# A streaming encoder layer on one core: GpSimd in place of VectorE multiplies the state space input matrices by the step powers

## The chip, the cores and the metric

The kernel runs on one core of a Trainium2 chip. The metric is the device time of one execution in microseconds (us). The kernel is written instruction by instruction: each engine (TensorE, VectorE, ScalarE, GpSimd, and SyncE, which only issues transfers) runs its own list in order, and semaphores tie the lists together.

## The reference, cut to what matters

One layer over 256 prompt tokens and 64 sample tokens: norm, one input projection (2048 to 4096 columns: state space input u, q, k, v), differential attention, a diagonal complex state space model (S5), an output projection, then a product-key expert block. The change touches the preparation of the S5 part, which depends on weights alone:

```python
dt = exp(log_dt)[:, None]
abar_r = exp(dt * ar) * cos(dt * ai);  abar_i = exp(dt * ar) * sin(dt * ai)
bbar_r = coef_r[..., None] * br - coef_i[..., None] * bi     # 64 groups x 64 states x 16 inputs
bbar_i = coef_r[..., None] * bi + coef_i[..., None] * br
bu_r = einsum('blgp,gnp->blgn', u, bbar_r)                   # bu_i alike
h = associative_scan(h[t] = abar * h[t-1] + bu[t])
y = einsum('blgn,gpn->blgp', h_r, c_re) - einsum('blgn,gpn->blgp', h_i, c_im) + d_skip * u
```

The kernel does the scan in chunks of 8 steps. For that it needs, for each step j of a chunk, the input matrix times the power of abar that carries the input to the end of the chunk: WX = abar^(7-j) * bbar, complex, for j = 0 to 7.

## The kernel before, in words

**The weight stream.** All weights pass through a ring of four slots of 128x2048 elements. Each slot holds four pieces of 128x512; the pieces of the front (input projection, GLU, output projection) are counted by p. For each piece ScalarE writes the high part (line 502, a copy rounded to fp32r), VectorE subtracts it from the ring to get the low part (`front_low(p)`, line 863, w_parts<-ring,w_parts), and TensorE multiplies with both. There are four buffers of parts, so ScalarE and VectorE can be at most some three pieces ahead of TensorE: ScalarE's piece p waits for `w_used` of p - 3, VectorE's for ScalarE's, TensorE's for `f_lo` of p + 1. SyncE's load of a ring slot waits for the low parts of the slot's last content.

**The order by hand.** Every engine's list for the front is one loop over p, and all other work stands at fixed p within it. On VectorE, from p = 20 on:

- `inputs_out(0, k)` at p = 20 to 23, and `inputs_out(1, ...)` at 34 and 35, two columns each: u from PSUM, four instructions for each k, the last a product with two inputs in SBUF (128x64)
- `input_matrices` at p = 22: bbar, by six chained operations of 512 elements
- `weighted_inputs(w)` after the low part of p = 24, 27, ... 45, for w = 0 to 7: WX[w % 2] for 8 of 32 group pairs, two products into WX and `tmp_wx` and their sum or difference, each of 8 x 8 x 16 = 1024 elements in each of 128 partitions, waited for one after another
- `output_blocks` at p = 29 and 31, `lambda_out` at 32, `direct_terms` at 37, `own_products` at 47 and 54, `segment_powers` at 49, then the state recurrence from p = 68 on

VectorE's helper `tt` (line 863) records every tensor_tensor, so all its sums and products show one line.

**Who uses WX.** TensorE's `own_kernels` (lines 1546, 1547) at p = 36 to 51, two group pairs at each p; at every eighth pair it waits for two more of the eight `wx`: 2 at p = 36, 4 at 40, 6 at 44, 8 at 48. Then `state_matrices` (line 1555) at p = 48 to 63 turns WX, and `segment_powers` writes over the place of bbar and of tmp_wx.

**GpSimd.** Its list: seven loads of S5 weights, squares of x for the norm (lines 431, 433), two memsets of c_bd; then it waits for `wt_tr` 16 (p = 63), clears `Tm`, and from the states on makes half of the output powers (`ca_parts`, lines 452 to 455: products of 4 x 8 x 16 = 512 elements with the same sort of broadcasts). Much later it makes low parts (line 473) and gathers expert rows.

**The pieces' lengths.** Up to p = 31 TensorE does 12 matmuls a piece (`input_columns`, lines 1499 to 1501), from p = 32 on 8 of 512 columns (`token_rows`, 1516 to 1522).

Of the kernel before, what the change touches and what calls it, by code (L numbers as in the profile page):

```python
# [12 lines left out]
ALU = mybir.AluOpType  # L13
# [3 lines left out]
P = 128  # L17
# [10 lines left out]
SSM_P, GROUPS, SSM_N = 16, 64, 64  # L28
GP = GROUPS // 2
STEP = 8  # L30
# [55 lines left out]
def build(nc, io):  # L86
# [5 lines left out]
    def sem(name):  # L92
        return ctx.enter_context(nc.semaphore(name))

    with ctx:
# [32 lines left out]
        def spread(ap, *shape):  # L128

            return ap.broadcast_to(list(shape))  # L130
# [22 lines left out]
        WX = [at(5120, GP, 128), at(9216, GP, 128)]  # L153
        tmp_wx = at(13312, 8, 128)
# [4 lines left out]
        PWR, PWI = at(20480, 9, GP), at(20768, 9, GP)  # L159
        bbar = [at(21056, 512), at(21568, 512)]  # L160
# [81 lines left out]
        def b_block(s):  # L242
            return a_block(s) + SECS[s]
# [4 lines left out]
        def bank(b, n=COLS):  # L248
# [2 lines left out]

        names = """consts g1 x0 x1 x2 x3 x_hi1 x_lo1 sq1 ones ss1 rb rbs rbt rtr rst s5in
            slot0 slot1 slot2 slot3 w_hi f_lo w_lo v_lo w_used
            u_out u_sv ug cbx in_out in_fold lam_e lam s5dt s5exp s5sin wx cbd k7mm k7o tm_mm tm tz
            wt_tr wt f_mm fs hp hc h_out ca cb y_mm y_gl y_sv0 y_sv1 y_in0 y_in1
            qsq hvar hstd q_ok k_ok qk_tr qkT v_out k_out cache zeros
            s_mm s_mx s_exp w_ready w_tr wT pv o_out ovar ostd o_ok o_tr o_hi o_lo
# [4 lines left out]
        S = {n: sem(n) for n in names}  # L262
# [56 lines left out]

        def ca_cols(ap):  # L320
            return ap.rearrange("p g (j n) -> p g j n", j=STEP)

        def ca_parts(x):

# [98 lines left out]
        @block.gpsimd  # L423
        def _(pool):
            for dst, src in S5IN:
                pool.dma_start(dst, src).then_inc(S["s5in"], 16)
            pool.memset(ones1, 1.0).then_inc(S["ones"], 1)
            for j in range(4):
                two = [slice(4 * j + 2 * k, 4 * j + 2 * k + 2) for k in range(2)]
                pool.wait_ge(S[f"x{j}"], 16)  # L430
                pool.tensor_tensor(sq1[:, 4 * j:4 * j + 4, :], x_raw[:, 4 * j:4 * j + 4, :], x_raw[:, 4 * j:4 * j + 4, :], ALU.mult).then_inc(S["sq1"], 1)
                pool.wait_ge(S["sq1"], 2 * j + 1)
                pool.tensor_tensor(sq1[:, two[0], :], sq1[:, two[0], :], sq1[:, two[1], :], ALU.add).then_inc(S["sq1"], 1)

            for k in range(2):
                pool.memset(c_bd[k], 0.0).then_inc(S["cbx"], 1)

            pool.wait_ge(S["wt_tr"], 16)
            pool.memset(Tm, 0.0).then_inc(S["tz"], 1)
            pool.wait_ge(S["tz"], 1)  # L440
            pool.wait_ge(S["k7o"], 3)
            pool.tensor_copy(Tm[:, :, P - SSM_P:], k7.rearrange("p (g n) -> p g n", g=GROUPS)).then_inc(S["tz"], 1)

            pool.wait_ge(S["hp"], 1)
            pool.dma_start(io["states"][:, 0, :], HP[:, SEGS - 2, SEG, :]).then_inc(S["h_out"], 16)
            pool.dma_start(io["states"][:, 1, :], HP[:, SEGS - 1, SEG, :]).then_inc(S["h_out"], 16)
            pool.wait_ge(S["hc"], 1)
            for x in range(8):
                rr, ri, cre, cim, ncim = ca_parts(x)
                if x >= 2:  # L450
                    pool.wait_ge(S["y_mm"], x - 1)
                pool.tensor_tensor(ca_cols(CA[x % 2][1]), rr, ncim, ALU.mult).then_inc(S["cb"], 1)
                pool.tensor_tensor(ca_cols(tmp_ca[1]), ri, cre, ALU.mult).then_inc(S["cb"], 1)
                pool.wait_ge(S["cb"], 3 * x + 2)
                pool.tensor_tensor(CA[x % 2][1], CA[x % 2][1], tmp_ca[1], ALU.subtract).then_inc(S["cb"], 1)
                pool.wait_ge(S["cb"], 3 * x + 3)

            pool.wait_ge(S["ca"], 8)
            pool.wait_ge(S["k_ok"], NT)
            pool.wait_ge(S["y_sv0"], 16 * STEP)  # L460
            pool.dma_start(yT[:, 0:4, :], io["y_tmp"].rearrange("(b p) t -> p b t", p=P)[:, 0:4, :]).then_inc(S["y_in0"], 16)
            pool.wait_ge(S["y_sv1"], 16 * STEP)
            pool.dma_start(yT[:, 4:8, :], io["y_tmp"].rearrange("(b p) t -> p b t", p=P)[:, 4:8, :]).then_inc(S["y_in1"], 16)
            pool.wait_ge(S["o_ok"], NT)
            pool.memset(ones2, 1.0).then_inc(S["ones"], 1)

            def low_parts(first, end):

                with pool.Fori(0, (end - first) // SLOTS) as i:
                    for k in range(SLOTS):  # L470
                        for q in range(4):
                            pool.wait_ge(S["w_hi"], i * (4 * SLOTS) + (4 * (first + k) + q + 1))
                            pool.tensor_tensor(w_parts[:, q, 1, :], ring[:, k, 512 * q:512 * (q + 1)], w_parts[:, q, 0, :].bitcast(F32),  # L473
                                               ALU.subtract).then_inc(S["w_lo"], 1)

            low_parts(B_PQ, B_DVE)

            pool.wait_ge(S["sid"], 64)
            pool.wait_ge(S["x_sv"], 16)
            pool.dma_start(acc, io["x_tmp"][:, :, 0:TP]).then_inc(S["acc_in"], 16)  # L480
            pool.wait_ge(S["xs_sv"], 16)
            for half in range(2):
                pool.dma_start(xs[64 * half:64 * half + 64, :], io["xs_tmp"]).then_inc(S["xs_in"], 16)
            pool.wait_ge(S["gs_mm"], TP // 4)
            for g in range(2 * PICKED):
                b, k = g % 3, g % PICKED
                if g >= 3:
                    pool.wait_ge(S["row_used"], g - 2)
                table = io["peer_u_rows"] if g < PICKED else io["peer_v"].rearrange("k p n -> (k p) n")
                pool.indirect_dma_start(rows[b], None, table, bass.IndirectOffsetOnAxis(ap=ids[:, k:k + 1], axis=0)).then_inc(S[f"gr{b}"], 16)  # L490
# [368 lines left out]
        def _(dve):  # L859
            chain = Chain(dve, "dve")  # L860

            def tt(out, a, b, op):
                return dve.tensor_tensor(out, a, b, op)  # L863
# [22 lines left out]
            four = (P, 8, STEP, SSM_P)  # L886

            def grp(ap):
                return ap.rearrange("p (g n) -> p g n", g=GP)

            def per_channel(ap):
                return spread(ap.unsqueeze(2), P, GP, SSM_P)
# [71 lines left out]
            def input_matrices():  # L964
                chain(dve.tensor_scalar(nci, bcin[:, 3, :], -1.0, None, ALU.mult))
                times(grp(bbar[0]), grp(bbar[1]), per_channel(cr), per_channel(ci), grp(bcin[:, 0, :]), grp(bcin[:, 1, :]), grp(tmp_small))

            def weighted_inputs(w):

                ri, g8 = w % 2, slice(8 * (w // 2), 8 * (w // 2) + 8)  # L970
                qr, qi = (spread(a[:, 1:9, g8].rearrange("p j g -> p g j").unsqueeze(3), *four) for a in (PWR, PWI))
                br, bi = (spread(grp(a)[:, g8].unsqueeze(2), *four) for a in bbar)
                x, y, op = (br, bi, ALU.subtract) if ri == 0 else (bi, br, ALU.add)
                dst = WX[ri][:, g8, :]
                chain.add(tt(ca_cols(dst), qr, x, ALU.mult))
                chain(tt(ca_cols(tmp_wx), qi, y, ALU.mult))
                tt(dst, dst, tmp_wx, op).then_inc(S["wx"], 1)
                dve.wait_ge(S["wx"], w + 1)

            def output_blocks(k):  # L980
                for par in range(2):
# [45 lines left out]
                tt(k7[:, 512 * i:512 * i + 512], bank(4 + i), k7[:, 512 * i:512 * i + 512], ALU.add).then_inc(S["k7o"], 1)  # L1027

            def segment_powers():
                chain.add(dve.tensor_copy(pw_r[:, 0, :], a8r[:, 0:GP]))  # L1030
                chain(dve.tensor_copy(pw_i[:, 0, :], a8n[:, GP:]))
                for k in (1, 2, 4):
                    by = (spread(pw_r[:, k - 1:k, :], P, k, GP), spread(pw_i[:, k - 1:k, :], P, k, GP))
                    times(pw_r[:, k:2 * k, :], pw_i[:, k:2 * k, :], pw_r[:, 0:k, :], pw_i[:, 0:k, :], *by, pw_t[:, 0:k, :])
                chain.add(dve.tensor_copy(AR[:, :, 0:GP], pw_r))
                chain.add(dve.tensor_copy(AR[:, :, GP:], pw_r))
                chain.add(dve.tensor_scalar(AN[:, :, 0:GP], pw_i, -1.0, None, ALU.mult))
                chain(dve.tensor_copy(AN[:, :, GP:], pw_i))
# [153 lines left out]
            for p in range(4 * B_PQ):  # L1192
# [36 lines left out]
                    lambdas()  # L1229
                if p == 32:  # L1230
                    lambda_out()
                if 24 <= p < 48 and p % 3 == 0:
                    weighted_inputs((p - 24) // 3)
                if p in (29, 31):
                    dve.wait_ge(S["cbx"], 2)
                    output_blocks((p - 29) // 2)
# [4 lines left out]
                if p == 49:  # L1241
                    segment_powers()
# [22 lines left out]
                for kind in range(2):  # L1265
                    n, late = divmod(p - Q_NORM[kind], 3)
# [113 lines left out]
            for e in range(TP // 8):  # L1380
                eight = slice(8 * e, 8 * e + 8)
# [65 lines left out]
            for s in range(SECTIONS):  # L1447
# [14 lines left out]
                for k in range(SECS[s]):  # L1462
                    j = b_block(s) + k
# [12 lines left out]
                    if s == 2 and k == 25:  # L1476
                        y, old = rows[0][0:T_SAMPLE, :], rows[1][0:T_SAMPLE, :]
# [514 lines left out]
```

## Time and profile before

| | us |
|---|---|
| median of 3 runs | 2296.26 |
| lowest, highest | 2295.03, 2297.24 |
| the profiled execution | 2292.85 |
| its span, first to last instruction | 2291.0 |
| mean granted TensorE clock | 0.991 of full |

| engine | busy us | share of the span |
|---|---|---|
| TensorE matmul | 2211.3 | 97% |
| TensorE weight load | 1995.1 | 87% |
| VectorE | 1679.4 | 73% |
| ScalarE | 1092.2 | 48% |
| GpSimd | 577.9 | 25% |

Times in the views are microseconds from the start of the span. PE is the matmul side of TensorE and PEld its weight loads, DVE is VectorE, ACT ScalarE, POOL GpSimd. An instruction's time runs from its start to its end with its write; on one engine the next may start before it ends. All tiles of the front lie in one tensor, `experts`, and so show that name; statistics lie in `small`. The share of busy time is a mean over stages that differ much; the page's slices show GpSimd with nothing to do in most of the first twelve fortieths. Line numbers are those of the kernel before.

### The profile page before, as it was taken

To read this page: it belongs to the slowest core of one execution; us is meant where nothing else is said; L and a number is where in the kernel's file an instruction comes from. 1 tells how busy PE (TensorE), PEld (TensorE's weight loads), DVE (VectorE), ACT (ScalarE), POOL (GpSimd) and SP (SyncE) were. 2 spreads that over 40 slices of the span, in tenths; PEclk is the share of its full clock that TensorE was granted. 3 is DMA by queue.
4 is the path that set the end of the run, shared out by engine and by line. 5 is a ranking of instruction groups with operands and counts; after the bars stand their busy time and mean duration, and the time that the engine had idled before them with its cause. 6 is when DMAs were issued, how large, how long until landed. Compare 5 with 4: busy or idle time off the path is not lost.

```text
span 2291.0 us, 37337 instructions
## 1 busy us (share of the span) xinstructions
PE 2211.3 (97%) x14125; PEld 1995.1 (87%) x14125; DVE 1679.4 (73%) x2869; ACT 1092.2 (48%) x1999; POOL 577.9 (25%) x440
## 2 busy tenths in 40 slices
PE   7899999899999989999999999999999999999998
PEld 7785788778899989999988889999988888999887
DVE  8957873565374791889388898777679998778866
ACT  4234335554344545554545554444455554445554
POOL 4001320000066899457511111111101111111100
PEclk9999999999999999999999999999999999999999
DMA  6542226323343444676788898888779988888964
GB/s 230 124 116 76 83 76 198 132 74 111 149 160 133 163 157 170 204 240 219 250 352 352 353 362 312 312 329 309 297 261 357 362 351 338 311 328 309 348 216 163
DMA packets 126535, 537.58 MB, mean 235 GB/s; under 512 B 27648, under 2 KB 61872, under 8 KB 65680
## 3 DMA queue, kind: packets, MB, share of 16 engines
q1 hardware_dynamic: 61888, 358.62, 44.1%
q0 software_dynamic: 19888, 139.85, 14.8%
q10 hardware_dynamic: 44640, 37.56, 5.3%
q8 instruction: 71, 1.16, 0.2%
q14 instruction: 48, 0.39, 0.1%
HBM read 507.02 MB, written 28.38 MB: 234 GB/s over the span
## 4 chain that ended last, share of the span: by engine, by line
PE 61%; issue 19%; POOL 12%; DVE 6%; ACT 1%; DMA 0%; POOLq 0%; ACTq 0%; DVEq 0%
POOL w_parts L473 12%; PE psum L1865 10%; PE psum L1867 10%; PE psum L1866 10%; PE psum L1492 7%; PE psum L1493 7%; PE psum L1494 7%; DVE experts L863 3%; PE psum L1516 2%; DVE w_parts L863 1%; PE psum L1518 1%; PE psum L1517 1%; PE psum L1601 1%; PE psum L1600 1%; PE psum L1602 1%
## 5 line engine op out<-in xcount | busy, mean ns | idle before, releaser
L502 ACT ACTIVATE w_parts<-ring 128x512 fp32r<-128x512 f32 x1296 | 817.5, 632 | 1019.4 <-PE psum L1494 504.7
L863 DVE TENSOR_TENSOR w_parts<-ring,w_parts 128x512 fp32r<-128x512 f32 x1040 | 711.6, 696 | 425.2 <-ACT w_parts L502 420.7
L1492 PE MATMUL psum<-x_parts,w_parts 128*128 128x256 f32 (+1 forms) x2624 | 774.7, 295 | 30.2 <-POOL w_parts L473 13.6
L1493 PE MATMUL psum<-x_parts,w_parts 128*128 128x256 f32 (+1 forms) x2624 | 760.2, 290 | 0.0
L1494 PE MATMUL psum<-x_parts,w_parts 128*128 128x256 f32 (+1 forms) x2624 | 760.2, 290 | 0.0
L1492 PEld LDWEIGHTS psum<-x_parts,w_parts 128*128 128x128 f32 x2624 | 503.5, 192 | 40.4 <-issue 17.5
L1493 PEld LDWEIGHTS psum<-x_parts,w_parts 128*128 128x128 f32 x2624 | 504.1, 192 | 0.7
L1494 PEld LDWEIGHTS psum<-x_parts,w_parts 128*128 128x128 f32 x2624 | 503.7, 192 | 0.0
L473 POOL TENSOR_TENSOR w_parts<-ring,w_parts 128x512 fp32r<-128x512 f32 x256 | 358.9, 1416 | 207.1 <-ACT w_parts L502 201.7
L1865 PE MATMUL psum<-w_parts,h_parts 128*128 128x512 f32 x1024 | 398.7, 389 | 3.2 <-DVE h_parts L863 2.5
L1866 PE MATMUL psum<-w_parts,h_parts 128*128 128x512 f32 x1024 | 398.4, 389 | 0.0
L1867 PE MATMUL psum<-w_parts,h_parts 128*128 128x512 f32 x1024 | 398.4, 389 | 0.0
L1865 PEld LDWEIGHTS psum<-w_parts,h_parts 128*128 128x128 f32 x1024 | 192.2, 188 | 43.3 <-DVE w_parts L863 2.9
L1867 PEld LDWEIGHTS psum<-w_parts,h_parts 128*128 128x128 f32 x1024 | 192.2, 188 | 40.1
L1866 PEld LDWEIGHTS psum<-w_parts,h_parts 128*128 128x128 f32 x1024 | 192.2, 188 | 39.8
L863 DVE TENSOR_TENSOR experts<-experts 128x256 f32<-128x256 f32 (+10 forms) x329 | 196.2, 607 | 8.2 <-ACT experts L631 2.9
L490 POOL DMA_INDIRECT experts<-in_peer_v,experts x64 | 74.1, 1158 | 462.1 <-DVE experts L1431 377.7
L490 POOL DMA_INDIRECT experts<-in_peer_u_rows,experts x64 | 73.4, 1147 | 426.9 <-DVE experts L1426 426.0
L1431 DVE SCALAR_TENSOR_TENSOR experts<-experts 128x2048 f32<-128x2048 f32 x63 | 147.8, 2346 | 0.0
L1426 DVE SCALAR_TENSOR_TENSOR experts<-experts 128x2048 f32<-128x2048 f32 x64 | 146.3, 2286 | 0.0
L863 DVE TENSOR_TENSOR experts<-psum,experts 128x1024 f32<-128x1024 f32 (+4 forms) x130 | 107.3, 866 | 13.6 <-PE psum L1494 12.4
L1516 PE MATMUL psum<-w_parts,x_parts 128*128 128x512 f32 x192 | 84.8, 442 | 9.8 <-DVE w_parts L863 9.1
(223 smaller groups left out, 1993.7 us busy)
## 6 DMA issues: line engine op xcount, KB each, us to landing
ring<-in_peer_u SPq DMA_DIRECT2D x128, 1024.0 KB, 4.9
ring<-in_peer_v SPq DMA_DIRECT2D x128, 1024.0 KB, 5.0
ring<-in_w_in SPq DMA_DIRECT2D x32, 1024.0 KB, 5.4
ring<-in_w_out SPq DMA_DIRECT2D x16, 1024.0 KB, 4.8
ring<-in_w_pq SPq DMA_DIRECT2D x16, 1024.0 KB, 4.8
g_tmp<-experts ACTq DMA_DIRECT2D x16, 1024.0 KB, 5.9
experts<-g_tmp ACTq DMA_DIRECT2D x16, 1024.0 KB, 8.2
experts<-in_xT SPq DMA_DIRECT2D x8, 640.0 KB, 9.0
```

Of the source, the lines that this page charges most:

```text
L473: pool.tensor_tensor(w_parts[:, q, 1, :], ring[:, k, 512 * q:512 * (q + 1)], w_parts[:, q, 0, :].bitcast(F32), ALU.subtract).then_inc(S["w ...
L490: pool.indirect_dma_start(rows[b], None, table, bass.IndirectOffsetOnAxis(ap=ids[:, k:k + 1], axis=0)).then_inc(S[f"gr{b}"], 16)
L502: act.activation(w_parts[:, q, 0, :], ring[:, b % SLOTS, 512 * q:512 * (q + 1)], ACT.Copy).then_inc(S["w_hi"], 1)
L863: return dve.tensor_tensor(out, a, b, op)
L1426: dve.scalar_tensor_tensor(row, row, 1.0, xs, ALU.mult, ALU.mult, accum_out=dots[:, k:k + 1]).then_inc(S["row_used"], 1)
L1431: dve.scalar_tensor_tensor(accs, row, coef[:, k:k + 1], accs, ALU.mult, ALU.add).then_inc(S["row_used"], 1)
L1492: pe.matmul(out, w_parts[:, q, 0, c], moving(0), start=start, stop=False)
L1493: pe.matmul(out, w_parts[:, q, 0, c], moving(1), start=False, stop=False)
L1494: return pe.matmul(out, w_parts[:, q, 1, c], moving(0), start=False, stop=stop)
L1865: pe.matmul(out, high, w_parts[:, q, 0, :], start=first, stop=False)
L1866: pe.matmul(out, high, w_parts[:, q, 1, :], start=False, stop=False)
L1867: ins = pe.matmul(out, low, w_parts[:, q, 0, :], start=False, stop=last)
```

## The change

GpSimd makes the eight `weighted_inputs` steps. The function moves from VectorE's list, where it stood at p = 24 to 45, to GpSimd's, behind the memsets of c_bd. VectorE signals `bbar` at the end of input_matrices, and GpSimd waits for it once; within a step it waits for its own two products (`wxp`), and after it for the result (`wx`). Instructions, operands and their shapes stay as they were. `segment_powers` gets a wait for all eight `wx`, since it writes where GpSimd still reads and writes.

```diff
         names = ...
-            u_out u_sv ug cbx in_out in_fold lam_e lam s5dt s5exp s5sin wx cbd k7mm k7o tm_mm tm tz
+            u_out u_sv ug cbx in_out in_fold lam_e lam s5dt s5exp s5sin bbar wxp wx cbd k7mm k7o tm_mm tm tz
+        def input_parts(g8):
+
+            eight = (P, 8, STEP, SSM_P)
+            powers = [spread(a[:, 1:9, g8].rearrange("p j g -> p g j").unsqueeze(3), *eight) for a in (PWR, PWI)]
+            return (*powers, *(spread(a.rearrange("p (g n) -> p g n", g=GP)[:, g8].unsqueeze(2), *eight) for a in bbar))
 # GpSimd
             for k in range(2):
                 pool.memset(c_bd[k], 0.0).then_inc(S["cbx"], 1)
+
+            pool.wait_ge(S["bbar"], 1)
+            for w in range(8):
+                ri, g8 = w % 2, slice(8 * (w // 2), 8 * (w // 2) + 8)
+                qr, qi, br, bi = input_parts(g8)
+                x, y, op = (br, bi, ALU.subtract) if ri == 0 else (bi, br, ALU.add)
+                dst = WX[ri][:, g8, :]
+                pool.tensor_tensor(ca_cols(dst), qr, x, ALU.mult).then_inc(S["wxp"], 1)
+                pool.tensor_tensor(ca_cols(tmp_wx), qi, y, ALU.mult).then_inc(S["wxp"], 1)
+                pool.wait_ge(S["wxp"], 2 * w + 2)
+                pool.tensor_tensor(dst, dst, tmp_wx, op).then_inc(S["wx"], 1)
+                pool.wait_ge(S["wx"], w + 1)
 # VectorE
             def input_matrices():
...
+                dve.sem_inc(S["bbar"], 1)
-
-            def weighted_inputs(w):
-
-                ri, g8 = w % 2, slice(8 * (w // 2), 8 * (w // 2) + 8)
-                qr, qi = (spread(a[:, 1:9, g8].rearrange("p j g -> p g j").unsqueeze(3), *four) for a in (PWR, PWI))
-                br, bi = (spread(grp(a)[:, g8].unsqueeze(2), *four) for a in bbar)
-                x, y, op = (br, bi, ALU.subtract) if ri == 0 else (bi, br, ALU.add)
-                dst = WX[ri][:, g8, :]
-                chain.add(tt(ca_cols(dst), qr, x, ALU.mult))
-                chain(tt(ca_cols(tmp_wx), qi, y, ALU.mult))
-                tt(dst, dst, tmp_wx, op).then_inc(S["wx"], 1)
-                dve.wait_ge(S["wx"], w + 1)
             def segment_powers():
+                dve.wait_ge(S["wx"], 8)
...
-                if 24 <= p < 48 and p % 3 == 0:
-                    weighted_inputs((p - 24) // 3)
```

## Rows read from the trace of the kernel before

**Rows 1.** The page: busy us, share of the span and instructions of each engine.

```profile
PE 2211.3 (97%) x14125; PEld 1995.1 (87%) x14125; DVE 1679.4 (73%) x2869; ACT 1092.2 (48%) x1999; POOL 577.9 (25%) x440
```

**Rows 2.** Busy us of each engine in a stretch (from:to, length), granted clock, DMA.

```profile
71.00:80.00 9.00, 9.00 (x51) 9.00 (x50) 8.90 (x10) 3.88 (x6) 0.00 (x0) 0.77 0.81 268
...
99.00:110.00 11.00, 8.92 (x51) 7.43 (x50) 10.86 (x13) 2.52 (x4) 0.00 (x0) 1.00 1.05 195
```

**Rows 3.** VectorE grouped by form, 67.6 to 100.05 us: busy us, mean ns, idle.

```profile
L863 DVE TENSOR_TENSOR experts<-experts 128x1024 f32<-128x1024 f32 x13 | 15.5, 1221 | 0.1
...
L863 DVE TENSOR_TENSOR w_parts<-ring,w_parts 128x512 fp32r<-128x512 f32 x14 | 9.4, 689 | 0.5
...
L863 DVE TENSOR_TENSOR experts<-experts 128x64 f32<-128x64 f32 x6 | 1.7, 286 | 0.2
...
L983 DVE COPY experts<-experts 64x512 f32<-64x512 f32 x4 | 1.7, 418 | 0.1
...
L921 DVE TENSOR_SCALAR small<-small 128x1 f32<-128x1 f32 x1 | 0.2, 154 | 0.0
```

**Rows 4.** Timeline of TensorE: start us, length us, instruction, idle before and releaser.

```profile
87.47 0.45 PE L1499 MATMUL psum<-x_parts,w_parts 128*128 128x384 f32 x1 [0.94 <-DVE w_parts L863]
...
89.34 0.39 PE L1516 MATMUL psum<-w_parts,x_parts 128*128 128x512 f32 x1
...
91.18 0.39 PE L1516 MATMUL psum<-w_parts,x_parts 128*128 128x512 f32 x1
...
100.13 0.50 PE L1516 MATMUL psum<-w_parts,x_parts 128*128 128x512 f32 x1 [0.76 <-DVE w_parts L863]
...
104.38 0.50 PE L1516 MATMUL psum<-w_parts,x_parts 128*128 128x512 f32 x1 [1.32 <-DVE w_parts L863]
...
107.14 0.48 PE L1516 MATMUL psum<-w_parts,x_parts 128*128 128x512 f32 x1
```

**Rows 5.** Timelines: end of input_matrices (VectorE), and GpSimd's next work.

```profile
66.93 0.69 DVE L863 TENSOR_TENSOR experts<-experts 128x512 f32<-128x512 f32 x1
...
184.87 6.94 POOL L439 MEMSET experts<- 128x8192 f32 x1 [157.84 <-PE psum L1555]
```

**Rows 6.** GpSimd alone: timeline, and line 473 (ns min/median/max).

```profile
254.66 1.11 POOL L452 TENSOR_TENSOR experts<-experts 128x512 f32<-128x512 f32 x1 [17.10 <-PE psum L1602]
...
255.73 1.17 POOL L453 TENSOR_TENSOR experts<-experts 128x512 f32<-128x512 f32 x1
...
L473 POOL TENSOR_TENSOR w_parts<-ring,w_parts x256: 1266/1296/3379, 616.2 to 1111.8; 128x512 fp32r<-128x512 f32 x128
```

**Rows 7.** Timelines of GpSimd and VectorE where both work.

```profile
228.17 1.48 POOL L452 TENSOR_TENSOR experts<-experts 128x512 f32<-128x512 f32 x1 [11.39 <-DVE experts L1078]
...
229.62 1.55 POOL L453 TENSOR_TENSOR experts<-experts 128x512 f32<-128x512 f32 x1
...
231.25 1.60 POOL L455 TENSOR_TENSOR experts<-experts 128x512 f32<-128x512 f32 x1
...
232.92 1.43 POOL L452 TENSOR_TENSOR experts<-experts 128x512 f32<-128x512 f32 x1
...
228.60 1.60 DVE L863 TENSOR_TENSOR experts<-experts 128x512 f32<-128x512 f32 x1
...
233.43 1.47 DVE L863 TENSOR_TENSOR w_parts<-ring,w_parts 128x512 fp32r<-128x512 f32 x1
...
10.61 2.36 POOL L431 TENSOR_TENSOR experts<-experts 128x1280 f32<-128x1280 f32 x1 [1.10 <-DMA experts<-in_xT]
...
10.72 2.81 DVE L863 TENSOR_TENSOR w_parts<-ring,w_parts 128x512 fp32r<-128x512 f32 x1
```

**Rows 8.** Timeline of VectorE: small and one-input instructions.

```profile
191.53 0.34 DVE L1052 COPY experts<-small 128x64 f32<-128x64 f32 x1
...
212.18 0.19 DVE L1067 COPY experts<-experts 128x64 f32<-128x64 f32 x1
...
317.05 0.25 DVE L1106 RECIPROCAL small<-small 128x16 f32<-128x16 f32 x1
```

## The prediction

> **What bounds the kernel now.** I read the page's busy shares first: TensorE 97%, VectorE 73%, GpSimd 25% [rows 1]. By these GpSimd has room. But they are means over the whole span, so the next view was the busy time by stretches, over the first 140 us where the moved work lies. There VectorE is busy 8.90 of 9 us and 10.86 of 11 us, and TensorE has gaps (8.92 of 11 us between 99 and 110) [rows 2]. The grouped instructions say what fills VectorE: between 67.6 and 100.05 us 13 of the 24 products of 128x1024 elements (15.5 us), and the other 12 rows (one straddles the cut) follow until 122.3; beside them 14 low parts (line 863, w_parts<-ring, one for each piece p of the weight stream), which TensorE waits for one by one [rows 3]. TensorE's timeline shows those waits: its pieces p = 31 and 36 and 37 start at 87.47, 100.13 and 104.38 us, each after a low part [rows 4]. From p = 36 each piece has the small products own_kernels with it and takes 2.76 us (104.38 to 107.14), which is more than VectorE needs, so from 107 us on TensorE sets the pace. So VectorE bounds the stretch from 67 to 104 us only. I call "the front" the time at which piece p = 37 starts, 104.38 us; what it moves by moves everything behind it, since TensorE is then busy without such gaps.
>
> **What goes.** VectorE loses 24 instructions of 1.22 us, issued about 1.14 apart: 3.6 us for each of 8 calls, 29 us in all. Only the calls w = 0 to 3, ahead of the low part of p = 36, and w = 4 between those of 36 and 37 lie on the front. If nothing else changed, TensorE would run from p = 31 on without gaps. p = 31 waited 0.94 us, so it could start near 86.4; it and the next four pieces take 1.87 and 4 times 1.84 us (87.47, 89.34, 91.18), p = 36 takes 2.8: p = 37 would start near 98.5, not at 104.38 [rows 4]. The most that the removal can bring is 6 us, not 29: the rest of VectorE's 29 us is covered by TensorE's own work.
>
> **What comes, and the wait that comes with it.** GpSimd makes the same 24 operations of 1024 elements. It starts when input_matrices is done, 66.93 + 0.69 = 67.6 us [rows 5]. Its queue is free: it sits idle for 157.84 us until its memset at 184.87 us [rows 5], so nothing waits behind the added waits on bbar, wxp and wx. The price of one is not in the trace, but the same form at half the size is: ca_parts builds the same kind of broadcasts (powers repeated along n, matrices along j) for 4 groups in place of 8. Undisturbed such products take 1.11 and 1.17 us, and a plain difference of 512 elements 1.27 to 1.30 [rows 6], a trio of 3.57 us. Disturbed, a trio takes 232.92 - 228.17 = 4.75 us [rows 7].
>
> **The two engines hold each other up.** This is the main term. At 228.17 us GpSimd starts a product; VectorE's product of 512 elements, started at 228.60, lasts 1.60 us, and a low part at 233.43 lasts 1.47 in place of the 0.69 of [rows 3]; GpSimd's, in turn, last 1.48 to 1.60 in place of 1.1 to 1.3 [rows 6, 7]. The starts show strict turns: VectorE's ends follow GpSimd's ends by some 0.5 us, one for one. The longer GpSimd's instruction, the longer the hold: behind one of 1280 elements that lasts 2.36 us a low part takes 2.81 [rows 7]. So while GpSimd works without pause, VectorE gets through one instruction with two SBUF inputs for each GpSimd instruction, whatever its own size.
>
> The period at 1024 elements: the disturbed trio of 4.75 us plus the extra elements. Doubling all of a trio's own time adds 3.57 (8.3 us); by the step from 1.29 us at 512 to 2.36 at 1280 elements, 1.4 ns each, it adds only 2.1 (6.9 us). That 1280 row reads one tensor twice, so I go nearer to the upper end: 7.8 us a trio, 2.6 us a turn. Eight trios take 62.4 us (55 to 66), and GpSimd is done at 130.1 us (123 to 134).
>
> Which VectorE instructions need a turn? From input_matrices to the low part of p = 36 inclusive: 14 low parts (p = 23 to 36), the 6 products of 128x64 that end inputs_out, 4 copies of output_blocks, 2 tiny ones of lambda_out; 26 [rows 3]. Those that read PSUM have one SBUF input; I let them go free, as the reciprocal at 317.05 us did, 0.25 us long in the middle of a GpSimd product [rows 8]. The copies I count: a copy at 191.53 us took 0.34 us and ended just behind GpSimd's memset (184.87 + 6.94), where the like one at 212.18 took 0.19 [rows 5, 8]. The Trainium skill, "SBUF — State Buffer", section "Who interferes with whom", says that VectorE and GpSimd share one port pair under an exclusive lock, that two SBUF inputs take it against a GpSimd instruction that reads SBUF, and that copies in a two-port mode take it too; the trace agrees for the products, with the one row above for copies. Were copies and the one-input half of lambda_out free, 5 turns would fall out and the sum would be some 8 to 10 us smaller.
>
> The 24 turns end at 130.1 us with the first product of the last pair in inputs_out. Two of the 26 are left, and they run undisturbed: 0.3 for the product's own end, 1.1 for the next block of inputs_out, 0.6 for the low part: 132.1. TensorE's p = 36 then starts at 132.2 where it started at 100.13, and p = 37, whose low part is ready at once since no product stands before it, 2.8 us later: 135.0 against 104.38, or 30.6 us later. The wx waits of own_kernels cost nothing then, for GpSimd has finished all eight; nor does the new wait in segment_powers (p = 49). The stage behind is TensorE's, so the slack of VectorE there gives nothing back.
>
> **TensorE's clock.** Between 100 and 132 us it would do 7 pieces of 1.84 us, 13 of 32. In this trace the granted clock was 0.77 of full over 71 to 80 us, part of it at the lower level of 1.2 GHz, after a wait for the same low parts [rows 2, 4]. The same low level at the restart costs half its length: I take 1.7 us, 0 to 5.
>
> **Sum:** 30.6 + 1.7 = 32.3 us. The profiled execution took 2292.85 us, so 2325.2 on its terms; it lay 3.4 us under the median of 2296.26, and 2328.6 stands against the median. I say 2328.
>
> **Rivals.**
> A (faster). VectorE isn't held at 1024 elements with these broadcasts, or GpSimd alone yields. Place: VectorE's order from p = 23 to 36. The removed work ahead of p = 36 is 4 times 3.6 = 14.6 us, so the balance for VectorE lies at a mean hold of 0.56 us for each of 26 instructions; rows 7 show 0.8 and 1.0 behind 512 elements and 2.1 behind 1280. Full gain 6 us, less up to 1.7 us for the last wx (67.6 + 62.4 = 130.0 against p = 48 near 128.4): 2290 to 2292. Against it: every overlap in rows 7.
> B. The small and one-input instructions go free (21 turns in place of 26) and a turn is 2.3 us: the low part of p = 36 comes at 67.6 + 21 x 2.3 + 1.4 = 117.3, p = 37 at 120.2, and direct_terms takes one more turn: 17 us, 2313.
> C. Larger turns: 8.3 us a trio and several low-clock stretches: 34.8 + 5 = 40 us, 2336.
> D. The delay is there but is absorbed later, for instance by transfers that TensorE now waits for. The ring's loads wait for low parts themselves and move with them: little for it; 2294 to 2300.
>
> **How the numbers follow.** The forecast with C has 0.76 (2318 to 2340), B 0.15 (2310 to 2318), A 0.06, D 0.03. The range 2310 to 2340 takes in the bounds of the turn, of the turns' number and of the clock. Within 0.2% (4.6 us) is about what a measurement of this kernel can't tell from no change. Faster 0.06, same 0.03, slower 0.91.
>
> **What would show it.** GpSimd: 24 products between 67.7 and about 130 us, 2.3 to 2.9 us each, back to back. VectorE: low parts in that stretch of 2 to 3 us in place of 0.69, one for each GpSimd product. TensorE: p = 37 near 135 us, gaps of 1 to 6 us before it, all ended by low parts, and none by wx; the stages behind unchanged in length. Wrong would be low parts of 0.7 us beside running GpSimd products, GpSimd products much longer than 3 us, or TensorE waiting for GpSimd in own_kernels.

## The result, and the profile after

| | before | changed |
|---|---|---|
| median us | 2296.44 (4 runs) | 2321.2 (4 runs) |
| lowest, highest | 2295.03, 2297.24 | 2317.29, 2322.35 |
| the profiled execution | 2292.85 | 2317.29 |
| its span | 2291.0 | 2315.5 |
| mean granted TensorE clock | 0.991 | 0.986 |

The ratio is 1.0104, with a 95% interval of 1.009 to 1.0118: the changed kernel is 24.8 us slower. 2328 was forecast, in a range of 2310 to 2340.

The view that tells the story is that of VectorE's instructions grouped by form (columns: count | busy us, mean ns | idle us), here from GpSimd's start to the start of piece p = 36. It answers to [rows 3]. `tt` is line 881 now, the copies of output_blocks 990.

```profile
L881 DVE TENSOR_TENSOR w_parts<-ring,w_parts 128x512 fp32r<-128x512 f32 x15 | 34.5, 2341 | 0.3
...
L990 DVE COPY experts<-experts 64x512 f32<-64x512 f32 x4 | 9.1, 2287 | 0.1
...
L881 DVE TENSOR_TENSOR experts<-experts 128x64 f32<-128x64 f32 x6 | 7.5, 1245 | 0.2
...
L881 DVE TENSOR_TENSOR experts<-psum,experts 128x256 f32<-128x256 f32 x6 | 3.9, 652 | 0.2 <-DVE experts L881 0.2
...
L881 DVE TENSOR_TENSOR small<-small 128x1 f32<-128x1 f32 x1 | 2.0, 1982 | 0.0
...
L939 DVE TENSOR_SCALAR small<-small 128x1 f32<-128x1 f32 x1 | 0.2, 154 | 0.0
```

Two rows of the same view of the kernel before, 67.6 to 100.05 us, stand for its products with one input from PSUM and for its product of one element:

```profile
L863 DVE TENSOR_TENSOR experts<-psum,experts 128x256 f32<-128x256 f32 x6 | 3.9, 655 | 0.0
...
L863 DVE TENSOR_TENSOR small<-small 128x1 f32<-128x1 f32 x1 | 0.2, 153 | 0.0
```

The 15 low parts are those of p = 23 to 37. A low part took 689 ns and takes 2341; a copy of 418 ns takes 2287; the products of 64 elements, 286 ns before, take 1245; the product of a single element takes 1982 ns where it took 153. What has one input from PSUM (652 ns, before 655) is as it was. VectorE has 29 us of work less and yet is busy for longer than before: the page gives it 1691.3 us, before 1679.4.

GpSimd's timeline (start us, length us), which has no row before but the idle one of [rows 5]: its first two products, the first product of three later trios, its last instruction, and the memset that follows:

```profile
67.76 2.02 POOL L450 TENSOR_TENSOR experts<-experts 128x1024 f32<-128x1024 f32 x1 [40.72 <-DVEq L985]
...
69.74 2.01 POOL L451 TENSOR_TENSOR experts<-experts 128x1024 f32<-128x1024 f32 x1
...
74.60 2.51 POOL L450 TENSOR_TENSOR experts<-experts 128x1024 f32<-128x1024 f32 x1
...
82.44 2.37 POOL L450 TENSOR_TENSOR experts<-experts 128x1024 f32<-128x1024 f32 x1
...
118.93 2.03 POOL L450 TENSOR_TENSOR experts<-experts 128x1024 f32<-128x1024 f32 x1
...
123.01 2.70 POOL L453 TENSOR_TENSOR experts<-experts 128x1024 f32<-128x1024 f32 x1
...
208.46 6.95 POOL L457 MEMSET experts<- 128x8192 f32 x1 [82.75 <-PE psum L1561]
```

The first two products are held up by nothing and take 2.02 and 2.01 us. The 24 instructions take from 67.76 to 125.71 us, 7.24 us a trio in the mean: the trio at 74.60 us, beside low parts that follow each other without a break, takes 7.84 us, the last one, from 118.93 us, 6.78.

TensorE's timeline, the pieces p = 30, 32, 35 and 36, and then p = 37, which answers to the last rows of [rows 4]:

```profile
94.99 0.69 PE L1505 MATMUL psum<-x_parts,w_parts 128*128 128x384 f32 x1 [5.10 <-DVE w_parts L881]
...
104.88 0.80 PE L1522 MATMUL psum<-w_parts,x_parts 128*128 128x512 f32 x1 [4.01 <-DVE w_parts L881]
...
116.64 0.50 PE L1522 MATMUL psum<-w_parts,x_parts 128*128 128x512 f32 x1 [1.56 <-DVE w_parts L881]
...
123.53 0.80 PE L1522 MATMUL psum<-w_parts,x_parts 128*128 128x512 f32 x1 [4.78 <-DVE w_parts L881]
...
127.86 0.48 PE L1522 MATMUL psum<-w_parts,x_parts 128*128 128x512 f32 x1
```

All of its waits in the stretch end at a low part ("<-DVE w_parts L881"); none ends at GpSimd. p = 37 starts at 127.86 us, 23.5 us later than the 104.38 of [rows 4]. The same shift stands further on: GpSimd's memset of Tm starts at 208.46 us, 23.6 us later than in [rows 5], so nothing is made up in between. The span grew by 24.5 us; the 0.9 us that are left are less than the 2.2 us by which executions of the kernel before differ.

Busy time by stretches (columns as in [rows 2]) shows who had room:

```profile
90.00:99.00 9.00, 4.01 (x15) 4.01 (x16) 8.82 (x5) 0.96 (x2) 8.77 (x5) 0.66 0.02 7
...
99.00:110.00 11.00, 6.35 (x21) 4.72 (x21) 10.75 (x7) 1.50 (x3) 10.77 (x6) 0.66 0.23 90
...
118.00:126.00 8.00, 3.22 (x10) 2.27 (x9) 7.93 (x7) 0.63 (x1) 7.55 (x4) 0.85 0.59 216
```

Between 90 and 110 us VectorE and GpSimd are both "busy" nearly all the time, TensorE 10.4 of 20 us, and its granted clock falls to 0.66. Most of VectorE's busy time there is waiting inside its instructions: a low part takes 2.3 us where it took 0.69.

### The profile page after: what moved, and what is told of

Read it like the earlier page. It is cut to its first block, busy times and chain, and to the rows that moved or that the text cites. A ratio compares the mean times of both kernels' runs of the same rounds, so it can differ in the third digit from the quotient of the medians.

```text
span 2315.5 us, 37330 instructions
## 1 busy us (share of the span) xinstructions
PE 2219.3 (96%) x14125; PEld 2000.3 (86%) x14125; DVE 1691.3 (73%) x2845; ACT 1093.3 (47%) x1999; POOL 635.1 (27%) x464
## 3 DMA queue, kind: packets, MB, share of 16 engines
q0 software_dynamic: 19888, 139.85, 14.6%
## 4 chain that ended last, share of the span: by engine, by line
PE 62%; issue 19%; POOL 12%; DVE 6%; ACT 0%; DMA 0%; POOLq 0%; ACTq 0%; DVEq 0%
POOL w_parts L491 12%; PE psum L1871 10%; PE psum L1872 10%; PE psum L1873 10%; PE psum L1498 7%; PE psum L1499 7%; PE psum L1500 7%; DVE experts L881 2%; DVE w_parts L881 2%; PE psum L1522 2%; PE psum L1524 1%; PE psum L1523 1%; PE psum L1607 1%; PE psum L1527 1%; PE psum L1528 1%
## 5 line engine op out<-in xcount | busy, mean ns | idle before, releaser
L881 DVE TENSOR_TENSOR w_parts<-ring,w_parts 128x512 fp32r<-128x512 f32 x1040 | 734.0, 718 | 437.1 <-ACT w_parts L520 432.8
L881 DVE TENSOR_TENSOR experts<-experts 128x256 f32<-128x256 f32 (+8 forms) x305 | 174.3, 580 | 8.0 <-ACT experts L649 2.9
L1432 DVE SCALAR_TENSOR_TENSOR experts<-experts 128x2048 f32<-128x2048 f32 x64 | 146.3, 2287 | 0.0
L881 DVE TENSOR_TENSOR experts<-psum,experts 128x1024 f32<-128x1024 f32 (+4 forms) x130 | 107.3, 866 | 13.8 <-PE psum L1500 12.4
```

The costliest lines, as they stand in the source:

```text
L1432: dve.scalar_tensor_tensor(row, row, 1.0, xs, ALU.mult, ALU.mult, accum_out=dots[:, k:k + 1]).then_inc(S["row_used"], 1)
```

## The experiments

The theory after the result was that of the prediction: an instruction of VectorE with two inputs in SBUF (or a copy) takes turns with GpSimd's instructions that read SBUF, each turn lasts about as long as one GpSimd instruction, and it costs time only up to the low part of p = 36, while VectorE sets the pace. The rivals: GpSimd's activity as such disturbs VectorE; TensorE waits for the matrices; the holds cost wherever they stand; what counts is GpSimd's total work. All kernels were timed against the kernel before; its median in the first four experiments was 2296.74 us and in the last three 2296.69.

### e1_memset: GpSimd busy without a pause, but reading nothing

```diff
-                pool.tensor_tensor(ca_cols(dst), qr, x, ALU.mult).then_inc(S["wxp"], 1)
-                pool.tensor_tensor(ca_cols(tmp_wx), qi, y, ALU.mult).then_inc(S["wxp"], 1)
-                pool.wait_ge(S["wxp"], 2 * w + 2)
-                pool.tensor_tensor(dst, dst, tmp_wx, op).then_inc(S["wx"], 1)
+                for n, part in enumerate((dst, tmp_wx, dst, tmp_wx, dst)):
+                    pool.memset(part, 0.01).then_inc(S["wxp"], 1)
+                    pool.wait_ge(S["wxp"], 5 * w + n + 1)
+                pool.memset(dst, 0.01).then_inc(S["wx"], 1)
```

> The changed kernel, but GpSimd's 24 operations that read are replaced by 48 memsets of 1024 elements (the products of matrices and powers are left out, WX holds a constant), so that GpSimd is busy from 67.8 to about 113 us but reads nothing. Theory (VectorE's instructions with two inputs in SBUF take turns with GpSimd's instructions that read SBUF, and the low parts up to p = 36 set the pace): low parts stay at 0.69 us, only the four copies of output_blocks are held, by up to 0.95 us each, p = 37 starts at 98.5 to 101 us, the time is 2290 to 2294 us. Rival 1 (GpSimd's occupancy as such, its semaphore traffic, or any access of its to SBUF holds VectorE up): low parts of 1.5 us and more, p = 37 above 110 us, 2303 us or more. Rival 2 (TensorE waits for the matrices, not for low parts): p = 37 stays near 128 less what the earlier wx give, and the waits end at GpSimd.

Measured: 2290.64 us, ratio 0.9973 (0.9964 to 0.9983). The kernel leaves the products out, and WX holds a constant. GpSimd works from 67.65 to 116.83 us, 49 us against 58 in the changed kernel, and without a pause beside all low parts up to that of p = 37. These are timeline rows of GpSimd and VectorE, the row of line 990 (ns min/median/max), and the start of p = 37 on TensorE:

```profile
73.70 5.00 POOL L451 MEMSET experts<- 128x1024 f32 x5
...
73.92 0.69 DVE L881 TENSOR_TENSOR w_parts<-ring,w_parts 128x512 fp32r<-128x512 f32 x1 [1.38 <-ACT w_parts L520]
...
79.77 5.67 POOL L451 MEMSET experts<- 128x1024 f32 x5
...
79.60 1.59 DVE L990 COPY experts<-experts 64x512 f32<-64x512 f32 x2
...
L990 DVE COPY experts<-experts x4: 412/984/1143, 79.6 to 83.4; 64x512 f32<-64x512 f32 x4
...
97.92 0.48 PE L1522 MATMUL psum<-w_parts,x_parts 128*128 128x512 f32 x1
```

The low parts beside running memsets take 0.69 us. So what holds the low parts up isn't GpSimd's activity, nor its semaphores, nor its writes. The four copies of output_blocks are the exception: 984 ns in the median and 1143 at most, where the kernel before has 418. TensorE has no wait for a low part or for GpSimd from 69.65 to 150 us, and p = 37 starts at 97.92 us, near the 98.5 us which the prediction gave for the removal alone. The time, 2290.64 us, lies in the range of the theory and 12 us under that of the first rival.

The Trainium skill states this split ("SBUF — State Buffer", "Who interferes with whom"): against a GpSimd instruction that only writes, two-input instructions don't contend and copies in a two-port mode do. The trace agrees: low parts take 0.69 us as before, copies 0.98 in place of 0.42. That these copies run in a two-port mode no row says.

### e3_halves: the same elements in twice as many instructions

```diff
...
+                for h in (slice(0, 4), slice(4, 8)):
+                    pool.tensor_tensor(ca_cols(dst)[:, h], qr[:, h], x[:, h], ALU.mult).then_inc(S["wxp"], 1)
+                    pool.tensor_tensor(ca_cols(tmp_wx)[:, h], qi[:, h], y[:, h], ALU.mult).then_inc(S["wxp"], 1)
...
+                pool.tensor_tensor(dst[:, 0:4], dst[:, 0:4], tmp_wx[:, 0:4], op).then_inc(S["wxp"], 1)
+                pool.tensor_tensor(dst[:, 4:8], dst[:, 4:8], tmp_wx[:, 4:8], op).then_inc(S["wx"], 1)
...
```

> The changed kernel with each of GpSimd's operations split into two of 512 elements: the same elements, twice the instructions, and by the rows at 512 elements more GpSimd time in all (48 turns of about 1.5 us, 72 us, against 58). Theory (one VectorE instruction for each GpSimd instruction, so the number of turns up to p = 36 stays at 23 to 26 and each gets shorter): low parts of 1.5 to 1.9 us, p = 36 near 108 and p = 37 near 111 us where the changed kernel has 123.5 and 127.9; GpSimd is done near 139 us, just ahead of its last reader; time 2302 to 2308 us. Rival (what counts is GpSimd's work in total, or a share of bandwidth): p = 37 at 127 us or later, 2321 us or more.

Measured: 2303.21 us, ratio 1.0026 (1.0017 to 1.0036). GpSimd works longer than in the changed kernel (to 136.98 against 125.71 us), and yet 18 of the 24.8 us are gone: not the total work but the length of one instruction counts. These are timeline rows of VectorE and GpSimd, of TensorE (p = 36 and 37, and the wait at 143.85 us) and of VectorE again, and a row of busy time by stretches:

```profile
96.50 0.29 DVE L884 TENSOR_TENSOR experts<-experts 128x64 f32<-128x64 f32 x1
...
96.52 1.18 POOL L451 TENSOR_TENSOR experts<-experts 128x512 f32<-128x512 f32 x1
...
102.53 0.50 PE L1525 MATMUL psum<-w_parts,x_parts 128*128 128x512 f32 x1 [0.97 <-DVE w_parts L884]
...
105.31 0.48 PE L1525 MATMUL psum<-w_parts,x_parts 128*128 128x512 f32 x1
...
143.85 0.62 PE L1525 MATMUL psum<-w_parts,x_parts 128*128 128x512 f32 x1 [2.14 <-DVE w_parts L884]
...
137.00 0.18 DVE L1041 COPY experts<-small 128x32 f32<-128x32 f32 x1 [5.74 <-POOL experts L455]
...
142.00:150.00 8.00, 6.15 (x39) 5.20 (x40) 4.19 (x10) 1.29 (x3) 0.00 (x0) 0.79 0.37 133
```

The low part of p = 36 comes behind GpSimd's 24th instruction here and behind its 23rd in the changed kernel, but GpSimd's instructions start 1.43 us apart in place of 2.42 up to there: the number of turns stayed, their length fell.

The time was within what I had written, but by luck: two errors cancel. p = 36 and 37 start at 102.5 and 105.3 us, not at 108 and 111: between 95 and 102 us four of the 64-element products took 0.28 to 0.38 us. They came at or shortly before the change from one GpSimd instruction to the next (96.50 against 96.52 us) and were hardly held. And a loss stands where I expected none: VectorE's new wait for all eight wx in segment_powers (line 1041) held it for 5.74 us, TensorE then lacked the low part at 143.85 us (2.14 us), and its clock was 0.79 in the stretch around it.

### e2_late and e6_behind: the holds where TensorE sets the pace

In both VectorE makes w = 0 to 3 at their old places and GpSimd w = 4 to 7; they differ in what releases it.

```diff
 # both, parts of the edit
...
+                if p in (24, 27, 30, 33):
+                    weighted_inputs((p - 24) // 3)
...
-            for w in range(8):
+            for w in range(4, 8):
...
 # e2_late
+                if p == 36:
+                    dve.sem_inc(S["bbar"], 1)
 # e6_behind
-            pool.wait_ge(S["bbar"], 1)
+            pool.wait_ge(S["f_lo"], 37)
...
-                if p == 37:
+                if p == 33:
                     direct_terms()
```

> VectorE makes the steps w = 0 to 3 at their old places, GpSimd w = 4 to 7, released after the low part of p = 36, where TensorE sets the pace with pieces of 2.72 us. Theory (a hold costs only where VectorE sets the pace): low parts of 2.0 to 2.6 us beside GpSimd from 100 to 129 us, but a turn of about 2.45 us fits into a piece; p = 37 starts near 103 us (w = 4 is gone from the front), direct_terms takes a turn of its own and may cost one wait of 2 to 3 us behind it; time 2294 to 2300 us. Rival (each hold costs time wherever it stands): 12 turns of 1.8 us, 2315 us or more.

Measured: 2298.11 us, ratio 1.001 (1.000 to 1.002). The timelines of GpSimd, VectorE and TensorE show that one turn came where it shouldn't:

```profile
99.33 2.02 POOL L450 TENSOR_TENSOR experts<-experts 128x1024 f32<-128x1024 f32 x1 [72.33 <-DVEq L1254]
...
99.36 4.98 DVE L881 TENSOR_TENSOR w_parts<-ring,w_parts 128x512 fp32r<-128x512 f32 x2
...
107.57 17.87 DVE L881 TENSOR_TENSOR w_parts<-ring,w_parts 128x512 fp32r<-128x512 f32 x7
...
101.96 0.80 PE L1537 MATMUL psum<-w_parts,x_parts 128*128 128x512 f32 x1 [2.61 <-DVE w_parts L881]
...
110.13 0.50 PE L1537 MATMUL psum<-w_parts,x_parts 128*128 128x512 f32 x1 [1.11 <-DVE w_parts L881]
```

The increment stands behind the low part of p = 36 in VectorE's list, but as it hangs on no instruction, it didn't wait for that low part to finish. GpSimd started at 99.33 us, 0.03 us ahead of the low part of p = 36, and held it: p = 36 starts at 101.96 in place of 100.13 us, and p = 37 at 106.13, 3 us later than expected. And direct_terms took a turn of its own (3.38 us against 1.22), which p = 38 waited for (1.11 us). Of the seven low parts from 107.57 us on, 2.55 us each, the first is the one that p = 38 waited for; the other six cost TensorE nothing.

> As e2_late (GpSimd makes w = 4 to 7 only), but GpSimd waits until the low part of p = 36 is written, and direct_terms stands at p = 33. Theory: turns of 2.45 us in pieces of 2.72 us cost nothing, w = 4 is gone from between the low parts of 36 and 37; p = 36 starts at 101 us (direct_terms stands ahead of it now, 1.1 us) and p = 37 2.8 us later, at 103.5 to 104, no waits for low parts behind it; time 2295 to 2297 us, the same as before or 1 us less. Rival (even there the holds cost): waits for low parts of 1 us and more behind p = 37, 2300 us or more.

Measured: 2297.1 us, ratio 1.0001 (0.9992 to 1.001).

```profile
100.41 26.79 DVE L881 TENSOR_TENSOR w_parts<-ring,w_parts 128x512 fp32r<-128x512 f32 x12
...
101.14 0.50 PE L1535 MATMUL psum<-w_parts,x_parts 128*128 128x512 f32 x1 [0.75 <-DVE w_parts L881]
...
103.90 0.48 PE L1535 MATMUL psum<-w_parts,x_parts 128*128 128x512 f32 x1
...
106.62 0.48 PE L1535 MATMUL psum<-w_parts,x_parts 128*128 128x512 f32 x1
...
109.33 0.48 PE L1535 MATMUL psum<-w_parts,x_parts 128*128 128x512 f32 x1
```

Twelve low parts take 26.79 us, and p = 37, 38, 39 follow p = 36 without a gap, in 2.7 us each. Half of the moved work with all its holds costs nothing here that can be measured. It also gains nothing measurable: p = 37 starts 0.5 us earlier than before. Where the holds stand decides, not their sum: the rival's 2300 us or more, with waits of 1 us behind p = 37, is out.

### e4_order: the price of the front without GpSimd

```diff
 # the kernel before, with
+WX_AT = (24, 27, 37, 39, 40, 42, 44, 46)
...
-                if 24 <= p < 48 and p % 3 == 0:
-                    weighted_inputs((p - 24) // 3)
+                if p in WX_AT:
+                    weighted_inputs(WX_AT.index(p))
...
-                if p == 37:
+                if p == 33:
                     direct_terms()
```

> The kernel before, all on VectorE, with other places in its order: the steps w = 2 to 7 stand behind the low parts of p = 37, 39, 40, 42, 44 and 46 (before: 30, 33, ... 45), direct_terms at p = 33. It tests the price of the front: only what stands ahead of the low part of p = 37 costs. Theory: TensorE runs from p = 31 on without waiting for low parts, p = 37 starts near 98.5 us in place of 104.4, the low parts of 38 and 40 come just in time; time 2290 to 2292 us, 4 to 6 us less than before. Rival (TensorE's gaps there have another cause, or come back at p = 38 to 48, where two steps must fit in four pieces): within 2 us of before, with new waits for low parts or for wx between 100 and 130 us.

Measured: 2289.52 us, ratio 0.9964 (0.995 to 0.9978): 7.2 us faster than before, and the fastest of all kernels that compute the whole. TensorE's timeline, and the busy time in two stretches, to be held against [rows 2]:

```profile
69.49 0.69 PE L1500 MATMUL psum<-x_parts,w_parts 128*128 128x384 f32 x1 [4.52 <-DVE w_parts L864]
...
98.02 0.48 PE L1517 MATMUL psum<-w_parts,x_parts 128*128 128x512 f32 x1
...
71.00:90.00 19.00, 19.00 (x113) 18.51 (x113) 18.14 (x30) 7.07 (x11) 0.00 (x0) 0.89 0.58 202
...
99.00:110.00 11.00, 11.00 (x66) 9.71 (x65) 10.86 (x13) 2.52 (x4) 0.00 (x0) 1.00 1.36 97
```

After 69.49 us no wait for a low part follows up to 150 us, and TensorE is busy for all of 19 and of 11 us. p = 37 starts at 98.02 us, like in e1_memset. VectorE does all the work itself and still gets the whole gain, since only the order of it was in the way.

### e7_both: e4's order, and GpSimd for the late half

```diff
 # e6_behind, with
+WX_AT = (24, 27, 37, 39)
...
-            pool.wait_ge(S["f_lo"], 37)
+            pool.wait_ge(S["f_lo"], 41)
```

> The order of e4_order for w = 0 to 3, and GpSimd makes w = 4 to 7 from the low part of p = 40 on. Here the deadlines of own_kernels should decide: GpSimd needs 14.5 us for two steps and starts near 104 us, so two are there near 119 and all near 133 to 134 us, while TensorE would ask for them at 117 and 128 us. Theory: p = 37 at 98 us as in e4_order, low parts held without a cost, but TensorE waits for wx, some 5 to 6 us in all; time 2294 to 2297 us, so worse than e4_order. Rival (GpSimd's steps are in time): 2289 to 2291 us.

Measured: 2296.83 us, ratio 1.0002 (0.9992 to 1.0011), 7.3 us behind e4_order.

```profile
98.01 0.48 PE L1536 MATMUL psum<-w_parts,x_parts 128*128 128x512 f32 x1
...
119.35 0.41 PE L1566 MATMUL psum<-experts 128*128 128x32 f32 x2 [0.28 <-POOL experts L454]
...
133.54 0.64 PE L1566 MATMUL psum<-experts 128*128 128x32 f32 x2 [3.07 <-POOL experts L454]
...
134.00:142.00 8.00, 8.00 (x35) 7.09 (x36) 7.35 (x26) 1.76 (x4) 0.00 (x0) 0.61 0.06 7
```

p = 37 starts at 98.01 us, and then the deadlines of own_kernels (line 1566) are missed: 0.28 us at p = 44 and 3.07 at p = 48, both ended by GpSimd. The waits are shorter than expected, but the clock adds its part: 0.61 granted over the 8 us behind the wait, by which I estimate 3.1 us of full rate lost. So the rival "TensorE waits for the matrices" exists, but it needs a front that is early; in the changed kernel GpSimd was done before p = 37.

### e5_small: five small instructions

```diff
 # the changed kernel, with
                 chain(dve.tensor_scalar(nci, bcin[:, 3, :], -1.0, None, ALU.mult))
+                dve.wait_ge(S["cbx"], 2)
+                for k in range(2):
+                    output_blocks(k)
...
-                if p == 32:
+                if p == 52:
                     lambda_out()
-                if p in (29, 31):
-                    dve.wait_ge(S["cbx"], 2)
-                    output_blocks((p - 29) // 2)
```

> The changed kernel with five small VectorE instructions taken out of the stretch in which GpSimd works: the four copies of output_blocks (0.42 us each) stand ahead of GpSimd's release, inside input_matrices, and lambda_out (two instructions on one element) stands at p = 52. Theory (each instruction that takes a turn costs a whole turn, whatever its size): five turns of 2.4 us less (four copies and the product of one element; lambda_out's other instruction already went free), some 1.8 us more ahead of GpSimd's start; p = 37 near 118 us in place of 127.9, time 9 to 10 us under the changed kernel, 2311 to 2313 us. Rival (they cost their own length): p = 37 at 126 to 128 us, time 2319 to 2322 us.

Measured: 2311.89 us, ratio 1.0071 (1.0055 to 1.0086), 9.3 us under the changed kernel.

```profile
69.76 2.02 POOL L450 TENSOR_TENSOR experts<-experts 128x1024 f32<-128x1024 f32 x1 [42.76 <-DVEq L988]
...
76.53 26.22 DVE L881 TENSOR_TENSOR w_parts<-ring,w_parts 128x512 fp32r<-128x512 f32 x11
...
112.40 0.79 PE L1522 MATMUL psum<-w_parts,x_parts 128*128 128x512 f32 x1 [1.74 <-DVE w_parts L881]
...
116.72 0.48 PE L1522 MATMUL psum<-w_parts,x_parts 128*128 128x512 f32 x1
...
120.58 0.50 PE L1522 MATMUL psum<-w_parts,x_parts 128*128 128x512 f32 x1 [0.95 <-DVE w_parts L881]
```

Eleven low parts in a row take 26.22 us, 2.38 each, one a turn. p = 37 starts at 116.72 us, 11.1 us earlier, even though GpSimd starts 2.0 us later, behind the copies; then direct_terms, which the changed kernel has behind GpSimd's end, takes a turn and gives 1 us back (the wait at 120.58). Counted from GpSimd's start, p = 37 gained 13 us: five instructions of 1.8 us in sum had cost five turns and a little.

## Why the prediction was right, and where its sizes were off

- **The reading of the bound** held. VectorE sets the pace up to the low part of p = 36, and the removal alone is worth 6 us: 98.5 us was forecast for p = 37, e1_memset and e4_order show 97.92 and 98.02.
- **The mechanism** held: turns, nearly a whole one for each instruction that takes one. e1_memset shows that the reads do it, e3_halves that the length of GpSimd's instruction counts, e5_small that the length of VectorE's doesn't.
- **Its size** was too large: 32.3 us in the sum, 24.8 measured. The turn was mis-sized first. I took 7.8 us a trio; it is 7.24 in the mean. Where low parts followed each other without a break the 7.8 is right (7.84 us for the trio at 74.60 us). I took it for all eight trios, but most of the others are shorter: VectorE doesn't always have an instruction ready that holds GpSimd (the first two products go unheld at 2.02 and 2.01 us, the trio beside inputs_out from 118.93 us takes 6.78). GpSimd ends at 125.7 and not at 130.1 us: 4.4 us.
- **The number of turns** was the second. I counted 26 and a tail behind GpSimd's end; p = 36 had its low part behind GpSimd's 23rd instruction. The tensor_scalar on one element went free (154 ns), a low part at 115.91 us passed in 0.68 us between two GpSimd instructions, and the inputs_out products waited less than a turn (1245 ns in the mean), since VectorE comes to them out of some 1 us of work from PSUM. With the first term p = 36 starts at 123.5 and not at 132.2 us.
- **The copies** were counted on one row, and rightly: 2287 ns each.
- **The clock**: 1.7 us was the estimate; p = 36 took 4.33 us (123.53 to 127.86) without a wait in place of 2.8, 1.5 us more, at a granted clock of 0.85 between 118 and 126 us. The low stretches between 90 and 110 us (0.66) cost nothing, as VectorE set the pace there. The wait that the prediction puts ahead of the low clock at 71 us (4.52 us, up to 69.53) is in the trace before, but not in its rows.
- **The waits added** cost nothing, as forecast: none of TensorE's waits ends at GpSimd, and segment_powers doesn't wait. They would have cost in a kernel with an earlier front (e7_both, e3_halves).
- **Rival B** (small instructions free, 2313) is refuted by the rows for them, though half its arithmetic came true: turns of 2.4 us and fewer of them. The time lies between B and the forecast.
- **The other rivals**: A (no hold) is refuted by low parts of 2341 ns. The balance of 0.56 us in it comes from 4 times 3.6 = 14.6, which should read 14.4; nothing hangs on it. C's 8.3 us a trio wasn't reached. D (absorbed later) is refuted by the memset that starts 23.6 us late.

## What to carry to other kernels

Ask first what is late at the place where the work stands, not which engine has room over the whole span; here a change of order on the same engine (e4_order) gained 7.2 us where moving the work lost 24.8. Work moved to GpSimd that reads SBUF lets VectorE through about once for each of GpSimd's instructions: count VectorE's two-input instructions and copies in the stretch and multiply by the length of one GpSimd instruction, as an upper estimate (here it gave 32.3 us where 24.8 were measured). If it has to be moved, put it where another engine's pace is longer than a turn (2.7 us a piece against 2.6 a turn in e6_behind, where GpSimd's 12 instructions take 30.7 us), and keep its instructions short; and release it by the semaphore of the instruction it must not overtake.

## What the runs showed of the hardware that I had not expected

- A product of one element in VectorE's list took 1.98 us beside GpSimd, 0.15 alone.
- Undisturbed, GpSimd needed 2.02 us for a 1024-element product with a broadcast in each input (at 67.76 us in the changed kernel), but 2.34 for the plain sum of the same size (at 131.15 us in e7_both).
- A wait of 3.07 us on TensorE in e7_both was followed by 8 us with 0.61 of the clock, which by the estimate above cost as much again as the wait.
